# Two transformer blocks on one core: the first modulation split into scale and shift, the first norm with tokens on partitions

**Trace summary.** How to read it: one execution, slowest core, us unless ns; L and a number is a source line. 1 busy time by engine, 2 the same in 40 slices (tenths; PEclk the granted TensorE clock), 3 DMA queues, 4 the chain that set the end, 5 groups by cost and what they waited for, 6 DMA issues and landing times.

```text
span 2235.4 us, 24839 instructions
## 1 busy us (share of the span) xinstructions
PE 2165.0 (97%) x10126; PEld 1289.8 (58%) x10126; DVE 967.1 (43%) x1403; ACT 396.1 (18%) x781; POOL 73.0 (3%) x92
## 2 busy tenths in 40 slices
PE   7999999999999999998999999999999899999998
PEld 3343488888886777855444444437884544444443
DVE  3883297787855544833112222215551322222222
ACT  3214222002113122842100000002000200000000
POOL 1100100000012000000000000001001000000000
PEclk9999999999999999998999999999999899999999
DMA  9316234567650112032899999997111599999996
GB/s 353 155 44 234 105 137 164 205 247 271 219 207 22 54 45 83 1 151 113 355 429 429 428 429 428 428 414 264 38 76 75 228 425 428 428 429 429 428 429 269
DMA packets 106459, 564.23 MB, mean 252 GB/s; under 512 B 8840, under 2 KB 17550, under 8 KB 78734
## 3 DMA queue, kind: packets, MB, share of 16 engines
q1 hardware_dynamic: 105952, 563.03, 62.6%
q10 hardware_dynamic: 430, 0.13, 0.0%
HBM read 561.04 MB, written 2.10 MB: 252 GB/s over the span
## 4 chain that ended last, share of the span: by engine, by line
PE 83%; DMA 11%; DVE 3%; ACT 1%; issue 1%; DVEq 0%; SPq 0%; POOL 0%; ACTq 0%
PE psum L1593 20%; PE psum L2036 16%; PE psum L1347 10%; PE psum L2022 8%; DMA ring<-in_moe_w_down_dram 6%; PE psum L2115 5%; PE psum L1741 4%; PE psum L2072 3%; PE psum L1765 3%; PE psum L1922 2%; DMA ring<-in_mlp_w_dram 2%; PE psum L1898 2%; PE psum L1873 2%; DMA ring<-in_moe_w_up_dram 2%; PE psum L1540 2%; PE psum L1489 1%
## 5 line engine op out<-in xcount | busy, mean ns | idle before, releaser
L2036 PE MATMUL psum<-ring,arena 128*64 128x512 f32 x2048 | 444.6, 593 | 5.1 <-DMA ring<-in_moe_w_up_dram 5.1
L2036 PEld LDWEIGHTS psum<-ring,arena 128*64 128x64 f32 x2048 | 145.0, 137 | 301.4 <-issue 287.0
L2022 PE MATMUL psum<-ring,arena 128*64 128x512 f32 x768 | 224.5, 594 | 2.1 <-DMA ring<-in_moe_w_down_dram 2.1
L2884 DVE TENSOR_TENSOR arena<-psum,arena 128x512 f32<-128x512 f32 x32 | 33.9, 1059 | 410.1 <-PE psum L2036 410.1
L1347 PE MATMUL psum<-hT,ring 128*128 128x512 f32 x416 | 180.6, 593 | 3.0 <-ACT hT L888 3.0
L1593 PE MATMUL psum<-ring 128*128 128x256 f32 x640 | 142.9, 380 | 3.8 <-DVE rstd L2467 3.8
L1593 PE MATMUL psum<-hT,ring 128*128 128x256 f32 x608 | 138.9, 385 | 0.8 <-ACT hT L882 0.8
L1347 PEld LDWEIGHTS psum<-hT,ring 128*128 128x128 f32 x416 | 78.6, 190 | 101.6 <-issue 96.9
L1593 PEld LDWEIGHTS psum<-ring 128*128 128x128 f32 x640 | 121.0, 190 | 23.6 <-issue 7.5
L2072 PEld LDWEIGHTS psum<-arena 128*128 128x128 f32 x1024 | 119.7, 196 | 14.0 <-issue 14.0
L1593 PEld LDWEIGHTS psum<-hT,ring 128*128 128x128 f32 x608 | 117.1, 193 | 18.4 <-issue 2.2
(11 more groups left out here) (384 smaller groups left out, 2555.9 us busy)
## 6 DMA issues: line engine op xcount, KB each, us to landing
ring<-in_moe_w_gate_dram SPq DMA_DIRECT2D x64, 2048.0 KB, 19.2
ring<-in_moe_w_up_dram SPq DMA_DIRECT2D x64, 2048.0 KB, 16.2
ring<-in_moe_w_down_dram SPq DMA_DIRECT2D x44, 2048.0 KB, 19.8
ring<-in_ada_w_dram SPq DMA_DIRECT2D x24, 2048.0 KB, 8.6
ring<-in_mlp_w_dram SPq DMA_DIRECT2D x16, 2048.0 KB, 8.6
hT<-in_moe_w_down_dram SPq DMA_DIRECT2D x16, 2048.0 KB, 14.5
ring<-in_w_mod_dram SPq DMA_DIRECT2D x12, 2048.0 KB, 12.7
ring<-in_conv_w_in_dram SPq DMA_DIRECT2D x6, 2048.0 KB, 19.4
```

What stands on the lines that cost most here:

```text
L2022: ins = pe.matmul(psum[64 * e:64 * e + 64, bank + nh, :], src[:, 4 * h + k, 64 * e:64 * e + 64], w[:, k, nh * N:(nh + 1) * N], start=h == ...
L2036: ins = pe.matmul(psum[64 * nh:64 * nh + 64, bank + e, :], src[:, 4 * h + k, 64 * e:64 * e + 64], w[:, k, nh * N:(nh + 1) * N], start=h == ...
```

**Old kernel.**

| what | before |
|---|---|
| device time, median of 3 | 2239.44 us (2238.3 to 2242.77) |
| profiled execution, its own time | 2237.22 us |
| its span | 2235.4 us |
| PE busy | 2165.0 us (97%) |
| DVE busy | 967.1 us (43%) |
| ACT busy | 396.1 us (18%) |
| chain that ended last | PE 83%, DMA 11%, DVE 3%, ACT 1%, issue 1% |
| mean granted TensorE clock | 0.987 |

**Reference program.**

```python
sc_l = jax.nn.silu(c)                                   # (1, 1024)
mod_l = (sc_l @ w_mod[i] + b_mod[i])[:, None, :]         # w_mod (1024, 6144)
sh1_l, s1_l, g1_l, sh2_l, s2_l, g2_l = jnp.split(mod_l, 6, axis=-1)
hl = modulate(rms_norm(xl, norm1_g[i]), sh1_l, s1_l)     # h * (1 + scale) + shift
# conformer_conv(hl, rows, ...), rows = 8 segments of 64 tokens
u = h @ w_pw1 + b_pw1                                   # w_pw1 (1024, 2048)
a, gate = jnp.split(u, 2, axis=-1)
u = a * jax.nn.sigmoid(gate)
u = dwconv(u.reshape(B * n_seg, L // n_seg, D), w_dw).reshape(B, L, D) + b_dw   # width 31
u = jax.nn.silu(layer_norm(u, ln_g, ln_b))
return u @ w_pw2 + b_pw2
...
```

**Modification.**

`w_mod`'s columns of the scale are loaded first, in two blocks, with feature 8p + k on partition p; the first block of `pw1`'s weights comes next, and the columns of the shift after that. PE computes the scale feature by feature in 64 matmuls with one moving column (`scale_part`). ACT takes the sums of squares of x with tokens on partitions, DVE inverts the roots, and PE widens them to all partitions. DVE writes `hT` without the shift. `pw1(0)` and `pw1(1)` run on that; the shift is computed behind `pw1(0)` (`shift_gemv`), its product with the first 512 columns of `pw1`'s weights is added to the bias of the first two feature tiles (`shift_bias`), and ACT adds the shift to `hT` before `pw1(2)`. The first constants are loaded from ACT's queue. The diff, without the lists of names, the new buffers and the renumbered waits:

```diff
@@ -144,7 +144,9 @@
 
...
     T_V = tiles(["dve"])
-    B_MOD = {0: add_mod(0)}
+    B_MOD = {}
+    B_SCALE = [add(mods[0][:, D:2 * D].rearrange("(p k) n -> p k n", k=DT)[:, 4 * b:4 * b + 4, :], ("scale_raw", 1))
+               for b in range(2)]
     T_PW1, T_CV, B_PW1 = {}, {}, {}
@@ -158,6 +160,9 @@
     for b in range(4):
...
                        ("tile_done", T_PW1[2 * b + 1] + 2))
+        if b == 0:
+            B_MOD[0] = [add(mods[0][512 * m:512 * m + 512, 0:D].rearrange("(k p) n -> p k n", p=P), ("mod_row", 1))
+                        for m in range(2)]
     B_MOD[1] = add_mod(1)
...
@@ -421,7 +428,7 @@
         landed = [sem(f"landed{i}") for i in range(RING)]
...
         for name in (
-            "vec_in", "taps_in", "x_in", "ctx_in", "const_in", "const_rest", "small_in", "stored",
+            "vec_in", "taps_in", "x_in", "c_in", "c_own", "scale_raw", "bias_raw", "pw1_bias", "ctx_in", "const_in", "const_rest", "small_in", "stored",
             "tile_done", "act_free", "dve_free", "act_link", "dve_link", "pool_link", "pads_zero",
...
@@ -651,7 +658,6 @@
                         .then_inc(S["small_in"], 16)
...
             sp.dma_start(x_tok[:, :, :], A["x"][0].rearrange("(t p) d -> p t d", p=P)).then_inc(S["x_in"], 16)
-            sp.dma_start(K[:, 0:K_FIRST], A["const_k"][:, 0:K_FIRST]).then_inc(S["const_in"], 16)
             for n in range(FIRST):
@@ -700,6 +706,11 @@
 
...
                 pool.wait_ge(S["mod_raw_ready"], rnd + 1 if rnd < 3 else rnd + 2)
+                if rnd == 0:
+                    link(pool.tensor_tensor(modv[:, 0, 0:8], mod_raw[:, 0, 0, 0:8], mod_raw[:, 0, 0, 8:16], ALU.add))
+                    pool.tensor_tensor(modv[:, 0, 0:8], modv[:, 0, 0:8], vecT[:, COL["b_mod0"]:COL["b_mod0"] + 8], ALU.add)\
+                        .then_inc(S["mod_ready"], 1)
+                    return
                 bias = vecT[:, COL[f"b_mod{a}"] + 16 * r:COL[f"b_mod{a}"] + 16 * r + 16]
...
@@ -738,7 +749,6 @@
                                    ALU.mult).then_inc(S["gains"], 1)
...
             mod_bias(0)
-            make_gain(0, 0, 8, ("norm1_g", 0))
             final_g = vecT[:, COL["final_g"]:COL["final_g"] + 8]
...
@@ -820,6 +830,8 @@
         @block.scalar
...
 
+            act.dma_start(K[:, 0:K_FIRST], A["const_k"][:, 0:K_FIRST]).then_inc(S["const_in"], 16)
+            act.dma_start(c_own[:, 0, :], A["c"][0].rearrange("(p k) -> p k", k=DT)).then_inc(S["c_in"], 16)
             for name, at in (("c", 0), ("c_2", 8), ("norm2_g", 32), ("norm1_g", 24), ("conv_b_pw1", 48),
...
@@ -903,15 +914,20 @@
             act.sem_inc(S["y_act"], 1)
...
             act.wait_ge(S["pads_zero"], 5)
-            squares(NORM1, xT, emptied(T_X))
-            root(NORM1)
+            act.wait_ge(S["c_in"], 16)
+            act.activation(c_own[:, 1, :], c_own[:, 0, :], ACT.Silu).then_inc(S["c_own"], 1)
+            act.wait_ge(S["x_in"], 16)
+            for t in range(NT):
+                ins = act.activation(carve(arena, 6656 + D * t, D), x_tok[:, t, :], ACT.Square,
+                                     accum_out=n_tok[:, 0, t:t + 1])
+            ins.then_inc(S["x_ms"], 1)
+            act.wait_ge(S["x_ms"], 1)
+            act.activation(n_tok[:, 0, :], n_tok[:, 0, :], ACT.Sqrt, scale=1.0 / D, bias=eps[:, 0:1]).then_inc(S["x_rms"], 1)
             act.wait_ge(*emptied(T_V)(0))
...
             mod_turned(0)
-            act.wait_ge(S["mod_ready"], 1)
-            shift(NORM1, hT, modv[:, 0, 0:8])
 
@@ -922,8 +938,12 @@
                     elif j >= 2:
...
                     col = COL["b_pw1"] + (8 if m == 0 else 0) + j
+                    bias = vecT[:, col:col + 1]
+                    if j < 2:
+                        act.wait_ge(S["pw1_bias"], 1)
+                        bias = pw1_bias[:, 2 * m + j:2 * m + j + 1]
                     act.activation(dst[:, j % 2, :], psum[:, t % 6, :], ACT.Sigmoid if m == 0 else ACT.Identity,
-                                   bias=vecT[:, col:col + 1]).then_inc(FREE["act"], 1)
+                                   bias=bias).then_inc(FREE["act"], 1)
 
@@ -944,6 +964,9 @@
                 pw1(2 * m)
...
                 pw1(2 * m + 1)
+                if m == 0:
+                    act.wait_ge(S["mod_ready"], 1)
+                    shift(NORM1, hT, modv[:, 0, 0:8])
                 conv_out(2 * m)
@@ -1478,10 +1501,7 @@
                 ins.then_inc(S["router_shift"], 1)
...
             def mod_gemv(rnd):
-                if rnd == 0:
-                    pe.wait_ge(S["c_silu"], 1)
-                else:
-                    pe.wait_ge(S["mod_raw_ready"], rnd)
+                pe.wait_ge(S["mod_raw_ready"], rnd)
                 for k in range(DT):
@@ -1512,21 +1532,62 @@
 
...
             pe.wait_ge(S["x_in"], 16)
+            def scale_part(b):
+
+                pe.wait_ge(S["c_own"], 1)
+                w = arrived(pe, B_SCALE[b])
+                for k in range(4):
+                    for j in range(DT):
+                        ins = pe.matmul(psum[:, MISC, j:j + 1], w[:, k, P * j:P * j + P], c_own[:, 1, 4 * b + k:4 * b + k + 1],
+                                        start=(b, k, j) == (0, 0, 0), stop=(b, k) == (1, 3), skip_group_check=True)
+                if b:
+                    ins.then_inc(S["scale_raw"], 1)
+
+            def shift_gemv():
+
+                pe.wait_ge(S["c_silu"], 1)
+                pe.wait_ge(S["gains"], 1)
+                for k in range(DT):
+                    w = arrived(pe, B_MOD[0][k // 4])
+                    for h in range(2):
+                        q = 2 * (k % 2) + h
+                        ins = pe.matmul(psum[32 * q:32 * q + 32, MISC, :], cpad[:, k, :], w[:, k % 4, h * N:(h + 1) * N],
+                                        start=k < 2, stop=k >= DT - 2, skip_group_check=True)
+                ins.then_inc(S["mod_row"], 1)
+
+            def shift_bias():
+
+                pe.wait_ge(S["mod_ready"], 1)
+                pe.wait_ge(S["scaled"], DT)
+                w = arrived(pe, B_PW1[0])
+                for m in range(2):
+                    for jj in range(2):
+                        for k in range(DT):
+                            ins = pe.matmul(psum[:, STAT, 2 * m + jj:2 * m + jj + 1], w[m][:, k, P * jj:P * jj + P],
+                                            modv[:, 0, k:k + 1], start=(m, jj, k) == (0, 0, 0), stop=k == DT - 1,
+                                            skip_group_check=True)
+                ins.then_inc(S["bias_raw"], 1)
+
             for j in range(DT):
                 turn_tile(T_X + j, [(x_tok[:, t, j * P:(j + 1) * P], P) for t in range(NT)])
-            norm_stat(NORM1)
+                if j == 5:
+                    scale_part(0)
+            pe.wait_ge(S["x_inv"], 1)
+            for tt in range(NT):
+                ins = pe.matmul(psum[:, STAT, tt * P:(tt + 1) * P], n_tok[:, 1, tt:tt + 1].to_broadcast([P, P]), ident,
+                                start=True, stop=True, skip_group_check=True)
+            ins.then_inc(S["x_wide"], 1)
             pe.wait_ge(S["vec_in"], 16 * N_VEC)
             turn_tile(T_V, [(vec_rows[0:VEC_ROWS[g], g, :], VEC_ROWS[g]) for g in (0, 1)])
-            mod_gemv(0)
-            mod_turn(0)
-
-            def pw1(j):
+            scale_part(1)
+
+            def pw1(j, ms=(0, 1)):
                 w = arrived(pe, B_PW1[j // 2])
-                for m in range(2):
+                for m in ms:
                     t = T_PW1[j] + m
                     begin(t)
-                    dense(t, w[m], (j % 2) * P, lambda k: hT[:, k, :], DT,
-                          ready=("h_ready", 0) if j == 0 and m == 0 else None).then_inc(S["tile_done"], 1)
+                    ready = ("scaled" if j == 0 else "h_ready", 0) if j in (0, 2) and m == 0 else None
+                    dense(t, w[m], (j % 2) * P, lambda k: hT[:, k, :], DT, ready=ready).then_inc(S["tile_done"], 1)
 
@@ -1552,14 +1613,20 @@
             for m in range(4):
...
                 if m == 0:
+                    shift_gemv()
                     pe.wait_ge(S["taps_in"], 16 * N_TAPS)
...
                     turn_tile(T_TAPS, [(vec_rows[0:VEC_ROWS[g], g, :], VEC_ROWS[g]) for g in range(2, 6)])
+                    mod_turn(0)
+                    pw1(1, (0,))
+                    shift_bias()
+                    pw1(1, (1,))
                 if m == 2:
-                    pe.wait_ge(S["rms_ready"], 1)
+                    pe.wait_ge(S["pw1_bias"], 1)
                 if m >= 2:
                     conv_mean(2 * m - 3)
-                pw1(2 * m + 1)
+                if m:
+                    pw1(2 * m + 1)
                 conv(2 * m)
...
@@ -2285,6 +2351,8 @@
             for j in range(DT):
...
                 dve.tensor_copy(xT[:, j, :], psum[:, (T_X + j) % 6, :]).then_inc(FREE["dve"], 1)
+            dve.wait_ge(S["x_rms"], 1)
+            dve.reciprocal(n_tok[:, 1, :], n_tok[:, 0, :]).then_inc(S["x_inv"], 1)
             dve.wait_ge(S["tile_done"], T_V + 1)
```

(48 more changed lines are left out.)

**Effect.** Slower: a run takes 1.2% more time than it did.

| what | before | after |
|---|---|---|
| device time, median of 4 runs each | 2240.64 us | 2268.09 us (2267.8 to 2270.81) |
| ratio, 95% interval | | 1.0121 (1.0109 to 1.0134) |
| span of the profiled execution | 2235.4 us | 2266.0 us |
| PE busy | 2165.0 us | 2197.5 us |
| mean granted TensorE clock | 0.987 | 0.978 |

The kernel is slower by 1.21%, some 27.5 us. The forecast had the sign, but 2268.09 lies above its range of 2248 to 2261. Nearly all of the loss is made ahead of conv(0): in the profiled executions it is 29.2 us late there, 29.6 at the mean of the convolutions, and 30.6 at the end of the span.

What follows compares the result with a forecast made beforehand. The prediction took the chain through PE as the bound, so the start of conv(0) counted. It came 15.9 us later, with perhaps 0.5 at conv(2): 2239.4 + 16.4 = 2255.8 us; predicted 2255.5, likely between 2248 and 2261.

Steps and rivals of the forecast that it cites:

- the sign: Whole kernel: slower by over 0.2% at chance 0.90, within 0.2% at 0.05, faster by over 0.2% at 0.05.
- The scale's price: Opening on PE: 64 one-column matmuls at about 0.24 us each, some 15.5 us, replacing the gemv of 7.12 us.
- The product behind it: First pointwise product, behind the scale: takes 13.97 us and ends at 49.0.
- the start of the product: End of the opening: the first pointwise product starts at about 35.0, only 2.3 us earlier than before.
- The bias: Behind half of pw1(1): 32 more matvecs take 7.7 us, and the bias is there at about 69.2.
- The GLU: DVE's GLU and ACT's spread ahead of conv(0): the same 12.4 us as before, from 69.2 to 81.6.
- PE's wait for the GLU: Ahead of conv(0): PE has only 7 us of pw1(1) left and idles for some 5.9 us.
- The sum: conv(0) starts at 81.6, 15.9 us later; with perhaps 0.5 us at conv(2), 16.4 us are added to the time.
- later stages: Behind conv(0): no later stage has slack to take up the delay.

**Why the direction was right and the size wrong.**

The kernel became slower by 27.5 us (1.21%, interval 1.09 to 1.34%) because the scale and a part of the bias are computed with one-column matmuls, which keep PE busy with a 128x128 weight load each and during which TensorE's granted clock fell from 1.00 to 0.50. The scale's 64 took 24.9 us where they replaced a product of 7.1 us that had made shift and scale together. The forecast was 16 us.

- **The scale's price. This step failed.** The prediction said that "one costs about 0.24 us and all 64 some 15.5 us", from two rows of such matmuls elsewhere in the kernel before. 0.24 is the cheaper row, 16 records in 1.9 us, which ran at full clock; the other, 32 records in 4.3 us, gives 0.27 and 17 us. They took 24.9 us. The clock fell from 1.00 to 0.50 within 3 us of them, with PE and its weight loads busy all the time. With each moving column merely repeated to 64 (and the bias's to 128) the clock held through the opening and the scale took 14.4 us. A price had been carried over without the clock that it was paid at. The trace of the kernel before already showed the fall: under 16 matmuls with one or 16 columns, from 1735.18 to 1739.09 us with PE busy throughout, it went from 1.00 to 0.50, and under 16 with one column, from 1523.65 to 1527.58 us, it did so too.
- **The product behind it.** The prediction left the first product at 13.97 us. It began at half clock and took 16.52; with the columns repeated it was 13.97 again, and it started at 35.25 where the prediction had said 35.0. At full clock the start of the product was forecast well, in part by luck: the matmuls took 14.4 us, not 15.5, and against that PE began 1.0 us later than forecast and waited 1.1 us for the scale's first weights. At the clock that the matmuls leave behind, the product started at 46.59.
- **The bias.** Its 32 matmuls were put at 7.7 us and took 9.6, again with the clock falling on the way. With the column repeated they took 7.2.
- **The GLU.** The prediction carried over 12.4 us from the end of the product to the convolution, plus 0.5 for the sum of the bias. It took 10.4 us. Before the change DVE's eight products took 8.56 us and ran beside two large operations of POOL (1.91 and 2.36 us); now POOL was done with those by 73.15 us, 14 us ahead of the products, and they take 5.57. A miss of 2.5 us the other way.
- **PE's wait for the GLU.** Predicted as 5.9 us ahead of conv(0), it was 0.97 us: the second half of `pw1(1)`, begun at half clock, took 9.5 us instead of 6.9, and the GLU was 2.5 us shorter. At full clock, with the columns repeated, the wait was there: 3.5 us. When ACT did not wait for the bias and PE still computed it, conv(0) came 2.0 us earlier and the single run took 2267.91 us against 2268.09.
- **The sum.** conv(0), the first convolution on PE, was to start 15.9 us later and started 29.2 us later: on top of the 15.9 came 11.6 from the opening (9.4 of them in the scale's matmuls), 2.5 from the product and 1.7 from there to the end of the bias's matmuls, less 2.5 from the GLU. That later stages would take up none of it was right: 29.6 us were left at the mean of the convolutions.

How the 27 us divide, by the ratios: with the scale computed as a row (16 matmuls with 512 columns, a copy, four transposes) the kernel took 2247.46 us, 22.4 us less. Leaving out the bias's matmuls and their wait on top of that, and with them the shift's part of the bias of two feature tiles, gave 2235.28 us, another 11.2 us less, and 0.29% under the kernel before. So the new order of loads, the norm by tokens, the scale as a row and the late shift together gained 6.5 us, with that part of the bias not paid for, and the two groups of one-column matmuls cost 33.6 more than a row for the scale and nothing for the bias. How much falls to each depends on the order: with the scale left in one-column matmuls, leaving out the bias's gave 15.5 us. Of the 33.6, the clock's part is estimated by the 11.9 us that repeating the columns gave back (some 5 us either way; 14.2 by the profiled spans); it may be more, as in that run the clock fell elsewhere, behind a wait of 3.5 us, and the convolution there took 1.7 us longer. The rest is what the one-column form costs at full clock and the wait for the bias; no run parts the two. Between one run and another the clock falls or holds at the same place in the opening (two kernels with the same opening took 14.00 and 15.70 us for the first product), and that moves single positions by 1 to 2 us, so differences of that size are not explained here.

The Trainium skill, "TensorE: Matmul & The Clock Gate", section "What's actually happening", says that the clock has two states, 1.2 and 2.4 GHz, and that a monitor chooses by how busy the engine has been. The two states are seen here, 0.50 and 1.00. Read as busy time, the rule would have kept the clock up through the scale's matmuls, which would have left the first product at about 35; the trace shows PE busy for 6.00 of 6.00 us at 0.50, and the measurement decides.

**What to carry to other kernels.**

A matmul with few moving columns cost its weight load: with 128x128 float32 weights, 32 of them took 7.1 us with 64 columns and 7.2 with 128, at full clock, and 13.5 us with one column at half clock, with weight loads busy nearly all the time. A run of one-column matmuls also left what came behind it at the lower clock: the first product took 16.52 us instead of 13.97. Computing a vector as a row, with the vector as the narrow weight and the matrix moving in 512 columns, took 3.6 us, with a copy and transposes of 0.6 and 0.7 behind, where 64 one-column matmuls took 24.9; the clock fell during it in one of three kernels, where it took 5.3. When a price is read from a row, read the granted clock there, and ask whether it will still be granted where the new work stands.

**What the runs showed of the hardware.**

**The clock fell while PE was busy.** Under one-column float32 matmuls, issued without a gap, the clock went from 1.00 to 0.50, in the kernel after (by 18 and by 79 us), with the scale as a row (by 56 us), and, with 16-column ones among them, in the kernel before (by 1739 us). With 64 or 128 columns on the same weights it stayed at 1.00, and the scale's 128 records took 14.4 us instead of 24.9.

**A wait of 3.5 us on PE was paid twice.** In two kernels, with the columns of the bias's matmuls repeated, the clock read 0.50 behind it and the convolution took 8.77 and 8.39 us instead of 7.07. Behind the waits of 0.97 and 1.41 us at the same place in two others it read 1.00, and behind one of 2.96 us ahead of the first product of the kernel before too.

**DVE beside POOL.** The line of DVE's GLU products of the kernel before, then of the kernel after (duration in ns, min/median/max):

```profile
L2309 DVE TENSOR_TENSOR arena<-arena x40: 673/682/2303, 53.5 to 178.8; 32x512 f32<-32x512 f32 x40
```

```profile
L2386 DVE TENSOR_TENSOR arena<-arena x40: 672/682/685, 87.5 to 208.4; 32x512 f32<-32x512 f32 x40
```

The longest took 2303 ns where POOL's operations of 53.11 to 57.34 us ran beside; with those moved away none took over 685 ns. One more place fits: in the kernel after an operation of DVE's own convolution took 2.43 us instead of 0.76 where one of POOL ran from 102.06 to 103.97. The Trainium skill, "GPSIMD Engine Reference", section "1. Specifications", says that POOL shares its SBUF interfaces with DVE, with contention for DVE instructions that have two SBUF inputs; these products have two, and the trace agrees, though no run moved POOL's work alone.
